# Last prompt tile and sample in another order, with other buffers for the late keys, in a streaming attention encoder on eight cores

**Profiler page.** The page is one execution under the profiler, slowest core; times in us unless marked ns, Lnnn a source line. Parts: engine busy times, 40 slices in busy tenths (PEclk is TensorE's granted clock), DMA queues, the critical chain, the costliest instruction groups (busy, mean ns, idle before and its releaser), DMA issues.

```text
span 1224.9 us, 23931 instructions; the slowest of 8 cores (1219.2 to 1224.9 us)
## 1 busy us (share of the span) xinstructions
PE 1147.7 (94%) x8066; PEld 564.5 (46%) x8216; DVE 729.1 (60%) x1491; ACT 636.5 (52%) x983; POOL 472.9 (39%) x518
## 2 busy tenths in 40 slices
PE   5988899999999999999999999999999999998766
PEld 2544444444444444444444444444444444444333
DVE  3764635656665555665666555566666656666444
ACT  3673435555555555555554555555555465555432
POOL 4742214334443334433444333443444433444430
PEclk9999999999999999999999999999999999999979
DMA  9999242333333333333333333333333334333651
GB/s 191 196 174 170 40 107 54 64 79 86 81 78 78 84 79 76 69 65 79 86 78 77 80 85 78 77 67 65 82 86 77 77 81 102 94 91 68 109 92 51
DMA packets 177894, 108.82 MB, mean 89 GB/s; under 512 B 155824, under 2 KB 161072, under 8 KB 175696
## 3 DMA queue, kind: packets, MB, share of 16 engines
q1 hardware_dynamic: 159520, 73.17, 24.0%
q0 software_dynamic: 18256, 34.12, 17.1%
HBM read 80.83 MB, written 21.50 MB: 84 GB/s over the span
## 4 chain that ended last, share of the span: by engine, by line
PE 85%; issue 5%; DVE 3%; DMA 3%; POOL 2%; ACT 1%; SPq 1%; DVEq 0%; ACTq 0%; POOLq 0%
PE psmm L322 46%; PE psmm L467 25%; PE pso L446 4%; PE pss L414 4%; PE psmm L484 2%; PE pss L405 2%; POOL st L1808 1%; SPq L1989 1%; DMA W_in<-w_in 1%; DMA actT<-zs 1%; DMA y<-xb 1%; PE psmm L900 0%; DMA xb<-xm 0%; DVE st L1322 0%; ACT ET L1041 0%
## 5 line engine op out<-in xcount | busy, mean ns | idle before, releaser
L322 PE MATMUL psmm<-W_in,xT 128*128 128x512 bf16 (+1 forms) x2652 | 619.7, 370 | 16.3 <-issue 9.2
L322 PEld LDWEIGHTS psmm<-W_in,xT 128*128 128x128 bf16 x2776 | 243.4, 98 | 247.3 <-issue 15.5
L1041 ACT ACTIVATE ET<-pss 128x1024 bf16<-128x1024 f32 x213 | 217.2, 1020 | 150.9 <-PE pss L414 127.0
L1808 POOL TENSOR_TENSOR st<-st,mhalf 128x8 f32<-128x8 f32 (+1 forms) x137 | 192.8, 1413 | 43.8 <-DVE st L1326 40.5
L1055 ACT ACTIVATE tg<-psmm,st 128x512 bf16<-128x512 f32 x128 | 87.9, 687 | 190.4 <-PE psmm L322 190.3
L1819 POOL TENSOR_TENSOR zs<-ont,zs 128x256 bf16<-128x256 f32 x126 | 83.9, 666 | 194.0 <-DVE ont L1421 193.9
L1395 DVE TENSOR_TENSOR ET<-ET,tabAs 128x1024 bf16<-128x1024 bf16 x64 | 44.0, 688 | 131.0 <-ACT ET L1041 131.0
L467 PE MATMUL psmm<-W_out,actT 128*128 128x512 bf16 x510 | 118.4, 385 | 2.9 <-DMA W_out<-w_out 2.2
L467 PE MATMUL psmm<-W_pg,actT 128*128 128x512 bf16 x496 | 115.8, 382 | 3.6 <-DVE W_pg L1494 1.9
L984 ACT ACTIVATE scr<-psmm 128x512 f32<-128x512 f32 (+1 forms) x137 | 70.8, 518 | 57.6 <-PE psmm L322 49.9
L1483 DVE SCALAR_TENSOR_TENSOR psmm<-t1t,psmm 128x512 f32<-128x512 f32 x64 | 41.7, 693 | 97.1 <-PE psmm L484 97.1
(11 more groups left out here) (210 smaller groups left out, 1338.2 us busy)
## 6 DMA issues: line engine op xcount, KB each, us to landing
y<-xb SPq DMA_DIRECT2D x32, 512.0 KB, 2.9
xb<-xm SPq DMA_DIRECT2D x29, 512.0 KB, 3.5
W_in<-w_in POOLq DMA_DIRECT2D x9, 1024.0 KB, 33.7
xT<-xmT POOLq DMA_DIRECT2D x28, 256.0 KB, 3.8
W_out<-xh POOLq DMA_DIRECT2D x4, 512.0 KB, 8.1
pT<-pmT POOLq DMA_DIRECT2D x32, 64.0 KB, 2.5
W_out<-w_out POOLq DMA_DIRECT2D x2, 1024.0 KB, 44.2
W_pg<-w_pg POOLq DMA_DIRECT2D x2, 1024.0 KB, 35.5
```

What stands on the lines that cost most here:

```text
L322: i = pe.matmul(bank[:, 0:w], xa[:, c * 128:(c + 1) * 128], W_in[ri][:, c, :], start=(c == 0), stop=(c == 7))
L1041: act.activation(out=E[:], in_=ps_s[:], func=AF.Exp)._wait_ge(m_sc, g).then_inc(a_e, 1)
L1808: pool.tensor_tensor(out=st[:, o + 26 + c:o + 26 + c + nh], in0=st[:, o + c:o + c + nh], in1=mhalf[:, 0:nh], op=ALU.pow)._wait_ge(rdy, n_( ...
```

**Old kernel.**

| what | value |
|---|---|
| time, median of 3 runs | 1226.74 us (1224.38 to 1228.27) |
| the profiled execution | 1226.43 us, span 1224.9 us on the slowest core |
| TensorE busy | 1147.7 us, 94% of the span |
| VectorE, ScalarE, GpSimd busy | 60%, 52%, 39% |
| chain that ended last | TensorE 85%, issue 5%, VectorE 3%, DMA 3%, GpSimd 2% |
| granted TensorE clock, mean of a core | 0.985 to 0.991 |

**Reference program.**

```python
def project(h, ...):
    u = rms_norm(h, g_in) @ w_in          # 1024 -> 5376 columns
    qa, ka, va, za, qb, kb, vb, zb, ga, gb = split(u)
    qa, ka, qb, kb = (rms_norm(heads(t), g) for t in (qa, ka, qb, kb))   # heads of 64

def sample_layer(h, p, ck_win, cv_win, ck_band, cv_band, lw):
    ka_all = concatenate([ck_win, ka]);  va_all = concatenate([cv_win, va])
    kb_all = concatenate([ck_band, kb]); vb_all = concatenate([cv_band, vb])
    oa = band_attention(qa, ka_all, va_all, alibi_bias, sink_win)
    ob = band_attention(qb, kb_all, vb_all, rel_pos_bias)
    branch_a = (oa * silu(za)) @ w_o_win
    branch_b = (ob * silu(zb)) @ w_o_band
    h = h + (sigmoid(ga) * branch_a + sigmoid(gb) * branch_b) @ w_out
    out = h + sigmoid(rms_norm(h, g_ple) @ w_ple_gate) * (p @ w_ple)
    return out, ka_all[-128:], va_all[-128:], kb_all[-512:], vb_all[-512:]
# the prompt layer: the same, with its own earlier chunks as keys and values
```

**Patch.** It acts on the last four tiles and the sample. Prompt keys that are to be stored lie in the gate buffer `tg` and not in `scr`; the wait for their store moves from the square to the gate. The sample's projections go in the order qb, qa, k, a, v; its key transposes go behind the last tile's band products. The cache loads change buffers, are interleaved with other work of GpSimd, and the window's values get a semaphore of their own. The prepared cached keys get semaphores of their own. The sample's own values go to the key piece and no longer to `t1`. In the tail the sample's dense products and their follow-up work stand ahead of the prompt's `pg`, `ple` and last updates. Cut to its core:

```diff
-        def kf_of(t): return skf if t == SM else scr[scr_of["k", t]]
-        def af_of(t): return saf if t == SM else scr[scr_of["a", t]]
+        def kf_of(t): return skf if t == SM else tg[t % 2].bitcast(F32)[:, 0:512]
+        def vf_of(t): return svf if t == SM else t1[:, 512:1024]
+        def af_of(t): return saf if t == SM else tg[t % 2].bitcast(F32)[:, 512:768]
 # ScalarE, sq(t, nm)
-                if nm == "k":
-                    let_go = (st_kv, 16 * nkv_out(t)) if kv_out(t) and t < SM else (d_sk, nkv(t))
-                elif nm == "a":
-                    let_go = (st_kva, 32) if t == LAST else (d_sa, na(t))
-                else:
-                    let_go = (d_sqa, nq(t)) if nm == "qa" else (d_sqb, nq(t))
+                let_go = {"k": (d_sk, nkv(t)), "a": (d_sa, na(t)), "qa": (d_sqa, nq(t)), "qb": (d_sqb, nq(t))}[nm]
 # ScalarE, gate(t, i)
                 if i == 0:
                     act.wait_ge(p_rx, nkv(t))
+                    if kv_out(t):
+                        act.wait_ge(st_kv, 16 * nkv_out(t))
+                if t == LAST and i == 2:
+                    act.wait_ge(st_kva, 32)
 # TensorE, last tile
             scores(t, 0)
             q_k_there(t, 1)
-            s_inproj("v", 0, 4)
+            s_inproj("qb", 0, 4)
             ob(t - 1)
             pv(t, "A", 0, [0])
             scores(t, 1)
-            s_inproj("v", 4, 8)
+            s_inproj("qb", 4, 8)
             q_k_there(t, 2)
+            s_inproj("qa", 0, 4)
+            scores(t, 2)
+            s_inproj("qa", 4, 8)
+            pv(t, "A", 0, [1])
             s_inproj("k", 0, 4)
-            scores(t, 2)
+            scores(t, 3)
             s_inproj("k", 4, 8)
-            pv(t, "A", 0, [1])
-            s_inproj("a", 0, 4)
-            scores(t, 3)
-            s_inproj("a", 4, 8)
             pv(t, "A", 1, [0, 1])
-            s_inproj("qa", 0, 4)
+            s_inproj("a")
             out(t - 1)
             pv(t, "B", 0, [2, 3])
             scores(t, 4)
-            s_inproj("qa", 4, 8)
+            s_inproj("v")
             pv(t, "B", 0, [4])
             scores(t, 5)
             q_k_there(t, 6)
-            s_inproj("qb", 0, 4)
+            s_pair(("z", SM), ("za", "zb"), 0, 4, mm["z"], (d_z, nz(SM, 0)))
             scores(t, 6)
-            s_inproj("qb", 4, 8)
-            k_tr(SM); a_tr(SM)
+            s_pair(("z", SM), ("za", "zb"), 4, 8, mm["z"])
+            q_tr(SM, "qb"); q_tr(SM, "qa")
             pv(t, "B", 0, [5])
-            s_pair(("z", SM), ("za", "zb"), 0, 4, mm["z"], (d_z, nz(SM, 0)))
+            pg(t - 1)
             pv(t, "B", 0, [6])
-            s_pair(("z", SM), ("za", "zb"), 4, 8, mm["z"])
-            q_tr(SM, "qa")
-            pg(t - 1)
-            q_tr(SM, "qb")
             pv(t, "B", 1, [2, 3, 4, 5, 6])
             ple(t - 1)
+            k_tr(SM); a_tr(SM)
             s_scores(0)
...
 # TensorE, tail
             s_tr(8, zs[SM % 2], (d_zsm, 2), (p_zs, npz(SM, 1)))
+            s_dense("ow", ...)
+            s_dense("ob", ...)
             z_tr(9, ("th", t, 0), mbuf, 0, (a_hc, nq(t)))
             z_tr(9, ("th", t, 1), mbuf, 1, (d_hc, nq(t)))
-            s_dense("ow", ...)
-            s_dense("ob", ...)
             dense(t, "pg", 0, 0, 4, (a_at, 8))
             dense(t, "pg", 1, 0, 4)
+            s_tr(10, sM[:, 0:512], (d_ob, n2(SM, 0)))
             dense(t, "pg", 0, 4, 8, (d_at, 9))
-            dense(t, "pg", 1, 4, 8)
-            s_tr(10, sM[:, 0:512], (d_ob, n2(SM, 0)))
-            ple(t)
             s_dense("out", ...)
+            dense(t, "pg", 1, 4, 8)
+            ple(t)
             s_tr(11, sM[:, 512:1024], (a_hc, nq(SM)))
 # ScalarE, tail
-            tp(t, 0); tp(t, 1)
             Xs = xball[:, SM % 3, 0:512]
             act.copy(sM[:, 512:1024], Xs)._wait_ge(d_x1, n2(SM, 0)).then_inc(a_hc, 1)
...
+            tp(t, 0); tp(t, 1)
 # VectorE, tail: gpl(t, 0); x2(t, 0); gpl(t, 1); x2(t, 1) moved from ahead of the
 # sample's first residual sum to behind its sum of squares
 # GpSimd, last tile
             rx(SM)
             cut(t)
-            pool.wait_ge(d_ob, n2(t - 1, 1))
-            pool.wait_ge(mm["v"], nkv(SM))
+            gated(t, 0)
+            rs(SM, "qb")
+            gated(t, 1)
+            rs(SM, "qa")
+            rs(SM, "k")
+            pool.wait_ge(mm["qb"], nq(SM))
             for i in range(4):
                 pool.dma_start(out=skb[:, i * 512:(i + 1) * 512], in_=ckb[i * 128:(i + 1) * 128, :]).then_inc(ld_ck, 16)
-            gated(t, 0)
-            rs(SM, "k")
-            gated(t, 1)
-            pool.wait_ge(mm["k"], nkv(SM))
+            pool.wait_ge(mm["qa"], nq(SM))
             pool.dma_start(out=ska, in_=ckw[:, :]).then_inc(ld_ck, 16)
             pool.memset(svb[:, :, :, 64:65].rearrange("p s h e -> p (s h) e"), 1.0).then_inc(p_con, 1)
             pool.memset(sva[:, :, 64:65], 1.0).then_inc(p_con, 1)
+            rs(SM, "a")
             pool.wait_ge(p_con, 5)
-            for i in range(4):
+            def cv_load(i):
                 pool.dma_start(out=svb[:, i, :, 0:64], in_=v3(cvb[i * 128:(i + 1) * 128, :], 64)).then_inc(ld_cv, 16)
-            pool.dma_start(out=sva[:, :, 0:64], in_=v3(cvw[:, :], 64)).then_inc(ld_cv, 16)
-            rs(SM, "a")
-            k_gain(SM); a_gain(SM)
-            rs(SM, "qa")
+            pool.dma_start(out=sva[:, :, 0:64], in_=v3(cvw[:, :], 64)).then_inc(ld_cva, 16)
+            cv_load(0)
             rh(t - 1)
-            rs(SM, "qb")
-            p_load(SM)
+            cv_load(1)
+            k_gain(SM)
+            cv_load(2)
+            a_gain(SM)
             gated(t, 2)
             gated(t, 3)
+            cv_load(3)
+            p_load(SM)
 # SyncE, last tile
+            h_turn(t - 1, 0); h_turn(t - 1, 1)
+            sp.wait_ge(ld_ck, 16 * 5)
+            turn(skaT, ska, tr_ska)
+            for i in range(4):
+                turn(skbT[:, i * 512:(i + 1) * 512], skb[:, i * 512:(i + 1) * 512], tr_sk)
             sp.wait_ge(d_vf, 5)
-            sp.dma_start(out=vbs[448:512, :], in_=t1[0:64, 512:1024]).then_inc(st_kvv, 16)
-            for i in range(4):
-                if i == 0:
-                    sp.wait_ge(ld_ck, 16 * 5)
-                turn(skbT[:, i * 512:(i + 1) * 512], skb[:, i * 512:(i + 1) * 512], tr_sk)
-            turn(skaT, ska, tr_ska)
-            h_turn(t - 1, 0); h_turn(t - 1, 1)
+            sp.dma_start(out=vbs[448:512, :], in_=vf_of(SM)[0:64, :]).then_inc(st_kvv, 16)
+            z_turn(t, 0)
+            z_turn(t, 1)
+            y_store(t - 1)
...
```

More of the change, by code:

```diff
@@ L159, in build @@
     piece_qb = W_in[PIDX["qb"]].rearrange("p c n -> p (c n)")
[L160 to L166, removed]
+    skb = piece_qb[:, 0:2048]
+    skbT = piece_qb[:, 2048:4096]
+    svb = piece_qa[:, 0:2080].rearrange("p (s h e) -> p s h e", s=4, e=65)
+    sva = piece_qa[:, 2080:2210].rearrange("p (h e) -> p h e", e=65)
+    ska = piece_qa[:, 2304:2432]
+    skaT = piece_qa[:, 2432:2560]
+    sA, sM, sT = piece_v[:, 0:1024], piece_v[:, 1024:2048], piece_v[:, 2048:3328].bitcast(F32)
     pairm = sT[:, 512:640]
-    piece_a = W_in[PIDX["a"]].rearrange("p c n -> p (c n)").bitcast(F32)
-    skf, saf = piece_a[:, 0:512], piece_a[:, 512:768]
+    skf, svf, saf = (piece_k[:, 0:1024].bitcast(F32), piece_k[:, 1024:2048].bitcast(F32),
+                     piece_k[:, 2048:2560].bitcast(F32))
     xont = actT.bitcast(F32)
@@ L182, in build @@
     ld_ow, ld_ob, ld_out, ld_pg, ld_pl = sem("ld_ow"), sem("ld_ob"), sem("ld_out"), sem("ld_pg"), sem("ld_pl")
-    ld_xsp, ld_ck, ld_cv = sem("ld_xsp"), sem("ld_ck"), sem("ld_cv")
+    ld_xsp, ld_ck, ld_cv, ld_cva = sem("ld_xsp"), sem("ld_ck"), sem("ld_cv"), sem("ld_cva")
     st_y = [sem(f"st_y{i}") for i in range(3)]
@@ L197, in build @@
                                                sem("a_tp"), sem("a_at"))
-    a_tab, a_sink = sem("a_tab"), sem("a_sink")
+    a_tab, a_sink, a_ska, a_skb = sem("a_tab"), sem("a_sink"), sem("a_ska"), sem("a_skb")
     d_con, d_xc, d_xT, d_xs = sem("d_con"), sem("d_xc"), sem("d_xT"), sem("d_xs")
@@ L756, in s_scores @@
                     pe.wait_ge(a_qa, 5)
-                    pe.wait_ge(a_ka, na(SM) + 1)
+                    pe.wait_ge(a_ska, 1)
+                if u == 1:
+                    pe.wait_ge(a_ka, na(SM))
                 if u == 2:
                     pe.wait_ge(a_qb, 5)
+                    pe.wait_ge(a_skb, 1)
                 if u == 6:
-                    pe.wait_ge(a_kb, nkv(SM) + 1)
-                if u == 2:
-                    pe.wait_ge(a_kb, nkv(SM) + 1)
+                    pe.wait_ge(a_kb, nkv(SM))
                 par = SM % 2
@@ L792, in s_pv @@
                         if u == 0:
-                            pe.wait_ge(ld_cv, 16 * 5)
+                            pe.wait_ge(ld_cva, 16)
+                        if u == 2:
+                            pe.wait_ge(ld_cv, 16 * 4)
                         if u in (0, 1):
@@ L830, in _ @@
             q_k_there(t, 0)
```

(91 more changed lines are left out.)

**Outcome.** The edit saved 1.4% of the run time.

The changed kernel takes 1208.87 us (median of 4 runs, 1207.16 to 1212.50) beside 1227.51 us of the kernel before: 18.6 us less, ratio 0.9857 with a 95% interval of 0.9828 to 0.9886. Timed once more in another session it took 1211.35 us beside 1227.92 us, ratio 0.9870 (0.9847 to 0.9893). The prediction was 1212 us, 1206 to 1220. In the profiled executions the span of the slowest core falls from 1224.9 to 1205.6 us, and the mean granted clock of a core rises from 0.985 to 0.991 before to 0.996 to 0.997.

What follows compares the result with a forecast made beforehand. TensorE was taken to bound the kernel until 1118 us, then chains through other engines; 3.5, 6, 2 and 3 us sum to 14.5 us, so 1226.7 - 14.5 = 1212.2 us, 8 times in 10 between 1206 and 1220 us.

Steps and rivals of the forecast that it cites:

- The late keys: 1118 to 1152 us: ScalarE's 6.9 us wait for a store out of a scratch buffer is met early; 3.5 us gained.
- the tail: Last 15 us: the sample's work ahead of prompt work removes a 1.90 us wait and some half idle time; 3 us.
- The blocked issue: Cache value load, 5.53 us in issue on GpSimd, delays key a's power and TensorE; 6 us, plus 2 us for clock.
- the idle term: Ahead of the sample's key transposes: of TensorE's 6.85 us wait, 6 us gained.
- the clock term: Ten microseconds behind that gap, at clock 0.59: up to 3.5 us, counted as 2 us for a new short wait.
- I count 6 us: Sample's key transposes: powers before value loads, transposes behind pg and band products, save 6 us of a 6.85 us wait.
- The other side: Blocked issue moves; with late-turned cached keys, 7 and 8 us waits in sample's attention; about 1228 us; within 0.3% 0.05, slower 0.03.

**Why the prediction was right, and where its terms were off.**

**The main cause.** The gain is 18.6 us as timed, of which the profiles place 15.1 to 15.8 us in the stretch that the change touches. Half of that, 7.8 us, is the last prompt tile, which fell from 42.85 to 35.03 us (mean of eight cores), because GpSimd no longer stands in the issue of the fourth cached value load ahead of the power for the sample's key a. With nothing but the value loads moved behind the powers, in the old kernel, that tile took 35.60 us; the sample's attention behind it gave back 1.9 us of that. The late keys give 4.0 us and the tail 2.5 to 3.5.

**The late keys: right, 3.5 us predicted, 4.0 measured.** The step was that ScalarE's wait for a store out of a scratch buffer holds up its exponentials and through them TensorE. With the late keys in the gate buffer and nothing else changed, the stretch from the W_ow product of the third tile from the end to the start of the last tile fell from 44.01 to 40.04 us, and the kernel took 1224.39 us beside 1227.84. One reading was off: the wait was placed in the stretch from 1118 to 1152 us, but it ended at 1118.35 us. What falls into that stretch is its effect, TensorE's wait of 1.88 us for the exponentials at 1120 us and shorter ones behind it.

**The blocked issue: the sum was right (8 us predicted, 7.8 measured), its two terms were not.** It was 6 us for the wait of 6.85 us ahead of the key transposes and 2 us for the clock, which had been put at up to 3.5 us and cut for a new short wait. On core 0 this stretch reads as follows before (columns: length, busy time of TensorE, its weight loads, VectorE, ScalarE and GpSimd, granted clock, DMA share, GB/s):

```profile
1137.65:1181.58 43.93, 32.02 (x232) 14.80 (x236) 19.95 (x44) 19.68 (x30) 20.04 (x26) 0.81 0.54 69
```

and after:

```profile
1133.96:1169.58 35.62, 27.71 (x234) 13.91 (x234) 20.31 (x45) 20.35 (x31) 19.97 (x26) 0.99 0.66 88
```

The same work kept TensorE busy for 32.02 us at a mean clock of 0.81 and for 27.71 us at 0.99. So 4.3 us of the 8.3 are clock, and only 4.0 us are idle time (11.9 against 7.9 us). Over the eight cores the means are 3.6 us of busy time (31.6 to 28.0) and 4.2 us of idle time (11.2 to 7.0); in the second profile of the changed kernel they are 2.6 and 4.5 us. So the idle term was 1.5 to 2 us too high and the clock term too low, and that they cancelled is luck. The step that failed is "I count 6 us": it took almost the whole gap as idle time saved and booked the new wait, a short one, against the clock alone. There are three new waits, of 2.45, 0.89 and 2.94 us, for the transposed activations, for the last tile's attention sums and for ScalarE, which prepares the cached keys ahead of the sample's first exponential. They eat nearly the whole gap; that 4.0 us of idle time went even so is because the smaller waits of this tile shrank from 5.1 to 1.6 us. With the value loads moved alone, and TensorE's order as before, the idle time was 5.7 us in the mean of eight cores. What the pg product took shows the clock; in the kernel before, core 0:

```profile
1172.30 5.13 PE L467 MATMUL psmm<-W_pg,actT 128*128 128x512 bf16 x15 [0.86 <-DVE qkn L1353]
```

After the change 16 matmuls of it took 3.61 us. The clock had fallen in the 6.8 us gap: behind it, from 1164.4 to 1172.0 us, the granted clock was 0.50, the lower of its two levels, 1.2 of 2.4 GHz. After the change it falls later and for less on this core, behind the wait of 2.94 us: it is 0.57 from 1169.5 to 1173.0 us, and one product of W_ow still takes 3.31 us where it took 1.89 us at a clock of 1.00. Not every core keeps the clock up: in this tile it is 0.95 on two of the eight, and in the second profile 0.91 to 0.95 on six, where the pg product takes 5.1 to 6.6 us again behind a wait of 2.3 to 3.3 us.

**What cured it.** Two reasons were named together, all powers ahead of the value loads and the key transposes later. For the wait ahead of the key transposes the first is enough, as the old kernel with only the loads moved shows; whether the later transposes alone would have been enough too, no run tested. Spreading the loads isn't needed: in one run they hold GpSimd 5.0 to 6.6 us again, and the kernel takes 1211.63 us, as the changed one does when timed again (1211.35 us).

**The tail: predicted 3 us, measured 2.5 to 3.5 us, in another place.** With the old order of the tail put back into the changed kernel, the two stretches from the last tile's W_ow product to the end took 3.5 us more in the trace; with the new order alone in the old kernel they took 2.5 us less, and eight of its nine runs lie 2.2 us below the old kernel in the mean. In the whole change these stretches gained 3.08 and 0.88 us, 4.0 together, so a part of that is not the tail's. The step that failed is to look for it in the last 15 us: most came ahead of the sample's W_ow product, where the wait of 1.89 us for the attention result gave way to one of 0.98 us, and where 0.72 us of prompt transposes no longer stand, which now fall into the last stretch. The wait of 1.90 us ahead of the transposes of the residual sum was predicted to go; it fell to 1.00 us, and now what ends it is the prompt's tanh on ScalarE.

**The other side.** The danger named was that the block isn't cured and moves to where it costs as much. It does move: with the value loads in one run behind the powers, the sample's attention waits 2.89 us for the window values and that stretch takes 1.9 us more. It cost a quarter of the 7.25 us gained, not all. In the changed kernel the window values go first and have a semaphore of their own, and no such wait is seen. The 7 and 8 us that were feared in the sample's attention appeared in no run.

**What is left of the 18.6 us.** 2.5 us lie ahead of the W_ow product of the third tile from the end, where the tiles take 34.1 us each in both kernels. The same changed kernel, profiled twice, reached that product at 1093.5 and at 1096.7 us, so the sum of 14.5 us is to be compared with 15.1 to 15.8 us, and the time of 1212 us with 1208.9 and 1211.4 us. Each put into the old kernel alone, the late keys, the moved value loads and the new tail shorten the way from that product to the end by 4.4, 5.1 and 2.6 us, 12.1 together. The other 3.0 to 3.7 us belong to the rest of the order (the window values first, with a semaphore of their own, the later key transposes, the new order of the sample's projections) or to its working together with these; no run takes them apart.

**What to carry to other kernels.**

Issue on GpSimd first the small computations that other engines wait for, then the DMAs; a DMA issue can stand for microseconds (4.6 to 6.6 us here), and everything behind it in program order stands with it. When a gap of several microseconds on TensorE is removed, count twice: the gap less the waits that come up behind it, and the busy time behind it at the two clocks. Compare kernels from a common mark shortly ahead of the changed code, on all cores, since the head alone moved by 3 us from one execution to the next.

**What the runs showed of the hardware.**

Only the value loads ever blocked. The four key loads, each written as 128 KB of bf16 and read in rows of 2 KB of fp32, were issued together in 2.21 to 2.24 us without a wait, in every kernel. The four value loads, as many bytes but read in pieces of 256 B, eight times as many, stood 4.6 to 6.6 us in the issue of the later ones, on every core of every kernel that issues them in one run. They did so also where the first of them came 10.9 us or more behind the key loads, with the DMA transposes of the cached keys all landed. With other work between them it was 0.2 to 1.8 us where it showed at all. This fits the Trainium skill, page "Perfetto Trace Analysis", section "DMA Instruction — SWDGE (GPSIMD)", by which DMA engines can begin to consume before GpSimd has written the last descriptor, "particularly if more descriptors are generated than fit in the descriptor buffer"; that it is this buffer that was full no run here shows, since for the same load neither the size of the pieces nor that of the buffer was varied.
